# Order of the split-precision matmuls in a decoder step: blocks chunk by chunk behind a norm, weight remainder last elsewhere, diagonals moved behind the norm

## The edit

In a unit behind a norm PE takes each chunk as it comes and does both blocks with it. In every other unit PE waits for the upper part of the weights alone, does the two matmuls with wH for all blocks and chunks, then waits for the remainder and does the matmuls with wL. The number of matmuls and of weight loads stays. GpSimd waits for the last chunk of norm 1 before it clears the pad and makes the diagonals.

```diff
-            pool.wait_ge(sq_done, 8)
+            pool.wait_ge(h_ready, 2 * KD)
             pool.memset(cP[:, :, 0:30], 0.0).then_inc(pad_ready, 1)
...
             def unit(n, parity, banks, k0, k1, H, L, first, last, norm=None):
 
-                pe.wait_ge(lo_done, n + 3)
-                for t in range(2):
+                if norm is not None:
+                    pe.wait_ge(lo_done, n + 3)
                     for k in range(k0, k1):
-                        if norm is not None and t == 0:
-
-                            pe.wait_ge(h_ready, KD * norm + k + 1)
-                        mm = product(banks + t, parity, (k - k0) * UW + t * P, H[:, k, :], L[:, k, :],
-                                     first and k == k0, last and k == k1 - 1)
+
+                        pe.wait_ge(h_ready, KD * norm + k + 1)
+                        for t in range(2):
+                            mm = product(banks + t, parity, (k - k0) * UW + t * P, H[:, k, :], L[:, k, :],
+                                         first and k == k0, last and k == k1 - 1)
+                else:
+                    blocks = [(t, k, (k - k0) * UW + t * P) for t in range(2) for k in range(k0, k1)]
+                    pe.wait_ge(hi_done, n + 1)
+                    for t, k, c in blocks:
+                        nc.tensor.matmul(ps[:, banks + t, 0:T], wH[parity][:, c:c + P], L[:, k, :], start=first and k == k0, stop=False)
+                        nc.tensor.matmul(ps[:, banks + t, 0:T], wH[parity][:, c:c + P], H[:, k, :], start=False, stop=False)
+                    pe.wait_ge(lo_done, n + 3)
+                    for t, k, c in blocks:
+                        mm = nc.tensor.matmul(ps[:, banks + t, 0:T], wL[parity][:, c:c + P], H[:, k, :], start=False, stop=last and k == k1 - 1)
                 mm.then_inc(unit_used, 1)
```

## The computation

```python
def modulate(x, g, shift, scale):
    return rmsnorm(x, g) * (1 + scale) + shift

def ffn_half(x, g, shift, scale, gate, w1, w2):
    a, b = jnp.split(modulate(x, g, shift, scale) @ w1, 2, axis=-1)
    return x + 0.5 * gate * ((jax.nn.silu(a) * b) @ w2)

def reference(...):
    for l in range(DEPTH):
        mp = adaln_params(c_prompt, ada_w[l], ada_b[l])
        xp = ffn_half(xp, norm_g[l, 0], mp[0], mp[1], mp[2], ffn_w1[l, 0], ffn_w2[l, 0])
        hp = modulate(xp, norm_g[l, 1], mp[3], mp[4])
        ...
            op, cst_p, _ = even_mix(hp, zero_hist, *prm)      # layer 0
        ...
            op, rc_p, rs_p, w_p = nsa_mix(hp, None, None, None, 0, *prm)   # layer 1
        xp = xp + mp[5] * op
        xp = ffn_half(xp, norm_g[l, 2], mp[6], mp[7], mp[8], ffn_w1[l, 1], ffn_w2[l, 1])
```

## Where the time went without the edit

| | before |
|---|---|
| time, median of 3 runs | 1815.81 us (1815.66 to 1824.41) |
| the profiled execution's own time | 1821.91 us |
| its span | 1820.2 us |
| PE (matmul) busy | 1613.7 us, 89% |
| VectorE (DVE) busy | 826.3 us, 45% |
| ScalarE (ACT) busy | 701.9 us, 39% |
| GpSimd (POOL) busy | 168.0 us, 9% |
| chain that ended last | PE 76%, DVE 9%, DMA 6%, ACT 5% |
| remainder of a unit's weights, DVE | 2074 ns mean, 176 times |
| upper part of a unit's weights, ACT | 1740 ns mean, 176 times |

### Profiler output for the unedited kernel

How to read it: one execution, slowest core, us unless ns; L and a number is a source line. 1 busy time by engine, 2 the same in 40 slices (tenths; PEclk the granted TensorE clock), 3 DMA queues, 4 the chain that set the end, 5 groups by cost and what they waited for, 6 DMA issues and landing times.

```text
span 1820.2 us, 31024 instructions
## 1 busy us (share of the span) xinstructions
PE 1613.7 (89%) x11896; PEld 1454.3 (80%) x11896; DVE 826.3 (45%) x1185; ACT 701.9 (39%) x866; POOL 168.0 (9%) x287
## 2 busy tenths in 40 slices
PE   4799999898799999799999798999986665799997
PEld 1499988796699998599999697888865444799997
DVE  0344443676454443354443432344266445554442
ACT  1333332341333333333333233565366455333332
POOL 6000000623020000000000001222211110000000
PEclk9699999899899999899999699999889887899999
DMA  9677677442266667766645453344443431345443
GB/s 259 212 233 226 221 240 247 127 147 69 88 206 228 207 217 246 231 198 218 209 158 163 141 162 83 81 114 130 184 152 140 139 139 47 116 141 165 163 146 104
DMA packets 261704, 304.74 MB, mean 167 GB/s; under 512 B 8793, under 2 KB 244417, under 8 KB 261496
## 3 DMA queue, kind: packets, MB, share of 16 engines
q1 hardware_dynamic: 253584, 274.96, 47.3%
q0 software_dynamic: 8048, 28.77, 4.6%
HBM read 300.51 MB, written 11.92 MB: 172 GB/s over the span
## 4 chain that ended last, share of the span: by engine, by line
PE 76%; DVE 9%; DMA 6%; ACT 5%; issue 2%; SPq 0%; POOLq 0%; POOL 0%; DVEq 0%; ACTq 0%
PE ps L1761 18%; PE ps L1763 17%; PE ps L1762 17%; PE ps L1986 7%; PE ps L1784 4%; DMA raw<-in_ffn_w_dram 3%; PE ps L1970 2%; DMA ada<-in_ada_w_dram 1%; DVE wL L1146 1%; ACT wH L739 1%; DMA kvw<-in_state_win_kv_dram 1%; PE ps L1799 1%; PE ps L2083 1%; PE ps L2157 1%; PE ps L1792 1%
## 5 line engine op out<-in xcount | busy, mean ns | idle before, releaser
L1761 PE MATMUL ps<-hH,wL 128*128 128x288 f32 x1824 | 558.2, 306 | 30.6 <-DVE hL L1203 12.2
L1146 DVE TENSOR_TENSOR wL<-raw,wH 128x2048 fp32r<-128x2048 f32 (+2 forms) x176 | 365.1, 2074 | 420.6 <-ACT wH L739 420.6
L739 ACT ACTIVATE wH<-raw 128x2048 fp32r<-128x2048 f32 (+2 forms) x176 | 306.2, 1740 | 640.7 <-PE ps L1763 528.1
L1762 PE MATMUL ps<-hL,wH 128*128 128x288 f32 x1824 | 545.8, 299 | 0.0
L1763 PE MATMUL ps<-hH,wH 128*128 128x288 f32 x1824 | 544.0, 298 | 0.0
L1761 PEld LDWEIGHTS ps<-hH,wL 128*128 128x128 f32 x1824 | 348.6, 191 | 53.3 <-issue 29.2
L1762 PEld LDWEIGHTS ps<-hL,wH 128*128 128x128 f32 x1824 | 350.6, 192 | 0.2
L1763 PEld LDWEIGHTS ps<-hH,wH 128*128 128x128 f32 x1824 | 350.7, 192 | 0.0
L1761 PE MATMUL ps<-hidH,wL 128*128 128x288 f32 x704 | 213.0, 303 | 9.0 <-DVE wL L1146 9.0
L1762 PE MATMUL ps<-hidL,wH 128*128 128x288 f32 x704 | 208.4, 296 | 0.0
L1763 PE MATMUL ps<-hidH,wH 128*128 128x288 f32 x704 | 208.0, 295 | 0.0
(11 more groups left out here) (366 smaller groups left out, 1683.5 us busy)
## 6 DMA issues: line engine op xcount, KB each, us to landing
raw<-in_ffn_w_dram SPq DMA_DIRECT2D x88, 1024.0 KB, 5.1
ada<-in_ada_w_dram SPq DMA_DIRECT2D x72, 1024.0 KB, 5.2
raw<-in_ffn_w_dram SPq DMA_DIRECT2D x32, 768.0 KB, 4.4
raw<-in_ffn_w_dram SPq DMA_DIRECT2D x32, 640.0 KB, 5.6
craw<-in_cache_cmp_kv_dram SPq DMA_DIRECT2D x64, 256.0 KB, 3.5
raw<-in_nsa_w_in_dram SPq DMA_DIRECT2D x10, 1024.0 KB, 5.3
raw<-in_even_w_in_dram SPq DMA_DIRECT2D x8, 1024.0 KB, 5.5
kvp<-in_cache_sel_kv_dram SPq DMA_DIRECT2D x32, 256.0 KB, 5.8
```

The lines of the kernel that those rows point to most:

```text
L739: nc.scalar.activation(wH[parity][:, 0:k * UW], raw[parity][:, 0:k * UW], ACT.Copy).then_inc(hi_done, 1)
L1146: nc.vector.tensor_tensor(wL[parity][:, 0:k * UW], raw[parity][:, 0:k * UW], wH[parity][:, 0:k * UW].bitcast(F32), ALU.subtract).then_inc( ...
L1761: nc.tensor.matmul(o, l_, rhsH, start=first, stop=False)
L1762: nc.tensor.matmul(o, h, rhsL, start=False, stop=False)
```

## Timing with the edit

Run time went down by 0.64%.

| | before | after |
|---|---|---|
| time, median in the comparison | 1818.86 us | 1806.61 us |
| ratio, 95% interval | | 0.9936 [0.9909, 0.9964] |
| profiled execution, its own time | 1821.91 us | 1806.61 us |
| its span | 1820.2 us | 1804.9 us |
| PE matmul busy | 1613.7 us | 1609.7 us |

The change gains 0.64%, about 11.6 us (0.0064 x 1818.86), where 21 us were forecast; 1806.61 us lies just above the forecast range (1785 to 1806). One of the seven runs before took 3919.13 us and is left out of the ratio.

What follows compares the result with a forecast made beforehand. The prediction took PE, 89% busy, as the bound of most stages. It summed 15 us behind norms, 1 for the diagonals and 5 for remainder waits to 21 us, giving about 1795 us, range 1785 to 1806.

Steps and rivals of the forecast that it cites:

- The step that failed: Behind norms: fewer products follow the last chunk, about 3 us for each of five norms, 15 us in all.
- The first count: First units behind norms, before the change: eight to nine products follow the last chunk, 3.5 to 5 us.
- The second: First units behind norms, after the change: two products follow the last chunk, 0.8 to 1.5 us.
- a clock that stays low through all sixteen products: Behind norms: clock at 0.50 for 12 us, no gain there; with slower convolution chain, about 1819 us; no separate chance.
- five waits for chunks: Behind norms: five recorded PE waits for chunks, 12.2 us in all, each taken to give about 3 us.
- 1 for the diagonals: Norm 1: moving GpSimd's diagonals frees 2 to 3 us of vector work, of which 1 us was counted.
- the remainder's term: Other units: starting on the upper weights removes 5 of 9.5 us of remainder waits; some starts only meet the next transfer.
- the diagonals would come in time: After norm 1: moved diagonals are still made before PE's convolution wants them, tens of us later.

Runs made afterwards that it cites:

- The two parts alone: Against the kernel before, one kernel changed only the order behind a norm (ratio 0.9953), another only put the remainder last in all other units (ratio 0.9946).

## Afterwards

### Why the prediction was wrong

**What decided it: the clock.** The kernel gained 11.6 us (ratio 0.9936 [0.9909, 0.9964]) instead of 21, because behind a norm PE runs at half its clock for as long as the chunks come. In the profiled pair the five norms gave 5.4 us where 15 were counted; most of what was gained, 11.5 of 15.3 us, came from the weight remainder put last. PE's idle while the norm is computed costs it the clock: in the changed kernel the granted clock was 0.50 for the first 3.9 to 6.2 us of the first unit of each norm. At that clock a product of three matmuls takes 0.72 us; VectorE makes a chunk each 0.79 us. So in the old order PE was busy 0.72 of each 0.79 us, and doing two products with each chunk instead of one only moves the backlog: PE falls behind the chunks. With extra matmuls in PE's idle stretch ahead of the chunks, which kept the clock at 1.00 all through the first units of norms 2 and 5 in either order, the new order shortened both from 9.26 to 6.61 us; without them, that of norm 2 went from 9.61 to 9.38 us. That comparison shows the cause, and the whole kernel answers in the same way: with extra matmuls and the old order it took 1818.20 us, with the same matmuls and the new order behind a norm 1803.84 us.

The Trainium skill, "TensorE: Matmul & The Clock Gate", Part 1, says that PE's clock has two levels and that which one is granted depends on how busy PE has lately been. The traces agree: the granted clock was 0.50 or 1.00 in the records; with the idle stretch filled it was 1.00 at the first product of all five norms and, in the new order, to the end of their first units. With the old order, in which PE idles between chunks, it fell to 0.50 for 3.4 us at two of the five.

**The step that failed.** The forecast counted eight to nine products (a product is the three matmuls for one chunk and one block) behind the last chunk before, two after, and so 3 us at each of five norms, 15 us. The first count held: nine products began behind the last chunk at each of the five. The second failed: after the change it was still seven or eight. "Two after" holds only where PE keeps up with the chunks, and two it was only in the kernel with extra matmuls and the new order. At norm 2 the last chunk landed 5.3 us behind the first product in all of these kernels; PE then needed 4.3 us more before and 4.0 after, but 1.3 with the extra matmuls. Norms 0, 2, 3 and 5 gave 0.53, 0.23, 0.32 and 1.20 us in the profiled executions, 2.3 us where 12 had been counted. The forecast had written down that a product takes twice 0.39 us at 0.50, and named a clock that stays low through all sixteen products as the way to no gain. But it did not set the time of two products at that clock (1.44 us measured) against the spacing of the chunks (0.79 us); a clock that was low only while the chunks came was enough. It took five waits for chunks, 12.2 us, as the sign that PE has idle along the chunks. They are waits for the first chunk of each norm: 12.9 us of them are left after the change.

**Norm 1 and the diagonals.** The forecast counted 3 us for the order and 1 for the diagonals. The first unit went from 12.28 to 9.17 us, with its chunks 0.79 us apart instead of 1.16, and it started 1.1 us earlier. How much of that belongs to the move of the diagonals is open. With the diagonals still made in the norm the chunks came 1.16 us apart in some executions and 0.83 in others: with nothing but the weight remainders put last, that unit took 9.42 us. No kernel with the move alone was run.

**The remainder last.** The direction was right and the term too small: 5 us were counted, since an earlier start was thought to meet the next weight transfer earlier. That happened at one of the eight starts: PE's wait behind a transfer ahead of the attention layer grew from 8.9 to 9.8 us. With this part alone the kernel took 1812.71 us, ratio 0.9946 [0.9921, 0.9971], 9.8 us less; the recorded waits for the remainder went from 9.5 us to none, with 0.5 us of a wait for an upper part in their place. In the example of the first FFN VectorE's 1.76 us for the remainder no longer stand between the upper part and PE. At one such unit the old wait of over 2 us had also been followed by some 3 us at granted clock 0.50, which cost 1.46 us more.

**The sum.** In the profiled pair 15.3 us of span went: 10 us of starts ahead of remainders and 1.5 us of a clock dip, 5.5 us in first units behind norms, 1.1 us of an earlier start of norm 1's and 0.75 us ahead of the first unit, less some 3 us given back, about 1 in the wait ahead of the attention layer and 2 within that layer. The 2 us within it and the 0.75 us at the start move from one execution to the next. The two parts alone measured 8.5 us (4.7 to 12.6) and 9.8 us (5.3 to 14.4), more together than the 11.6 us (6.5 to 16.6) of the whole change; the intervals are wide enough for that, and finer shares can't be read from these runs. That the time came within 1 us of the forecast range is luck in part: the remainder's term, counted at half of what it gave, made up for about half of what the norms fell short.

That the diagonals would come in time held: GpSimd made the first 44 from 344.7 to 389.7 us, and the convolution began at 393. That took 45 us instead of 31.6, within the time that there was.

### What to carry to other kernels

Before you count work as taken from behind the last arrival, compare the consumer's time for one piece, at the clock that it is granted there, with the spacing of the arrivals: only the idle between arrivals can be filled. Where PE waits for the first piece of a pipelined producer, look at the granted clock of the stretch behind it; a better order may pay only once the clock is kept up. Splitting a wait so that an engine starts on the operand that is ready first paid almost in full here (9.9 us of earlier starts, of which about 0.9 was lost in a later wait), because the two thirds of a unit that need only the upper part take longer than VectorE's work on the remainder (in the first FFN's example 24 matmuls of 0.13 us, about 3.2 us, against 1.76 us).

### What the runs showed of the hardware

- In a stretch of matmuls that was full from its first product on, the clock rose at different delays: 3.9 to 6.2 us in the kernel after and 3.8 to 6.2 us with only the order behind a norm changed. So the first unit of one norm (the last) took 8.36 us in one execution and 9.37 us in another with the same order of work.
- VectorE and GpSimd slow one another unevenly. With GpSimd at its diagonals, the two operations of VectorE for a chunk took 0.66 us each in the kernel before, but in the kernel with only the order behind a norm changed 0.47 and 0.51 us:

```profile
345.11 0.47 DVE L1196 SCALAR_TENSOR_TENSOR tmp<-xT,gs,rowt 128x256 f32<-128x256 f32 x1
345.50 0.51 DVE L1203 SCALAR_TENSOR_TENSOR hL<-tmp,adaT,hH 128x256 fp32r<-128x256 f32 x1
```

In that execution the first 44 diagonals took longer instead, 35.3 us against 31.6. In the kernel after, where they took 45 us, 35 of the 44 took about 0.60 us each; the other nine took 2.1 to 4.2 us, each beside VectorE instructions of 2.0 to 2.4 us. In the kernel before, three took 2.4 to 2.7 us. The Trainium skill, "GPSIMD Engine Reference", Key points, says that GpSimd shares its SBUF interfaces with VectorE and contends with instructions of two SBUF inputs. The traces agree that both slow down; which of the two pays differed between executions, and why was not settled.
